# A DeepNorm decoder layer: SyncE's weight store ahead of the load four blocks on

## The diff under test

In `use_weights(n)` of SyncE the block that stores use n is moved from behind the call of `load(n + 4)` to ahead of it. The waits themselves are the same.

```diff
             def use_weights(n):
                 q = uses[n]
-                if n + NS - 1 < len(uses):
-                    load(n + NS - 1)
                 if q.stored:
                     w.wait_ge(q.sem, q.value)
                     w.wait_ge(copied(q.blk)[0], copied(q.blk)[1] - 16)
                     e.dma_start(out=wbf[q.blk], in_=wsl[q.slot][:]).then_inc(copied(q.blk)[0], 16)
+                if n + NS - 1 < len(uses):
+                    load(n + NS - 1)
```

## What the kernel has to compute

```python
p = einsum("bsd,dc->bsc", x, w_in)        # x: (4, 8192, 1024) float32
b_a, c_a, v_a, val_b, gate_b, g_a, g_b = split(p)
y_a = (b_a * causal_conv3(c_a * v_a)) @ w_out_a
u   = causal_conv31(val_b * sigmoid(gate_b)) + conv_b_bias
y_b = silu(layernorm(u)) @ w_out_b
mix = (sigmoid(g_a) * y_a + sigmoid(g_b) * y_b) @ w_o
x1  = layernorm(alpha * x + mix)
x2  = layernorm(alpha * x1 + square(relu(x1 @ w_up)) @ w_down)   # w_up: 1024x4096
```

## Where the time went without the edit

| what | value |
|---|---|
| time, median of 3 runs (lowest to highest) | 2387.88 us (2194.48 to 2505.93) |
| the profiled execution's own time | 2190.7 us |
| its span, slowest core (all cores) | 2189.2 us (2174.5 to 2189.2) |
| TensorE matmul busy | 2110.6 us, 96% |
| VectorE, ScalarE, GpSimd busy | 48%, 42%, 30% |
| DMA moved | 413.40 MB, mean 189 GB/s |
| `wsl<-wbf` loads on SyncE | 226 of 1024 KB, median 6.3 us to landing |
| `wbf<-wsl` stores on SyncE | 22 of 1024 KB, median 21.6 us to landing |
| chain that ended last | TensorE 80%, DMA 13%, of it `wbf<-wsl` 6% |

### Its profile

The page is one execution under the profiler, slowest core; times in us unless marked ns, Lnnn a source line. Parts: engine busy times, 40 slices in busy tenths (PEclk is TensorE's granted clock), DMA queues, the critical chain, the costliest instruction groups (busy, mean ns, idle before and its releaser), DMA issues.

```text
span 2189.2 us, 33633 instructions; the slowest of 8 cores (2174.5 to 2189.2 us)
## 1 busy us (share of the span) xinstructions
PE 2110.6 (96%) x11370; PEld 982.0 (45%) x11570; DVE 1060.5 (48%) x1453; ACT 908.6 (42%) x1442; POOL 645.8 (30%) x542
## 2 busy tenths in 40 slices
PE   6999999889999989999999999999999999999997
PEld 2444444334444434444444444444444444444456
DVE  2221363822356023732567547853686367743604
ACT  1111232354336514464335533562347334652473
POOL 1000040514414043505432234404450444040232
PEclk9999999999999999999999999999999999999999
DMA  9997859899767996677867667675768666646476
GB/s 158 140 157 134 206 146 213 210 210 175 220 198 186 211 230 192 196 201 162 268 199 183 188 194 210 177 193 178 204 174 215 180 189 181 180 143 183 147 214 207
DMA packets 114889, 413.40 MB, mean 189 GB/s; under 512 B 14624, under 2 KB 61984, under 8 KB 74784
## 3 DMA queue, kind: packets, MB, share of 16 engines
q1 hardware_dynamic: 90576, 310.49, 49.4%
q0 software_dynamic: 13776, 81.86, 23.1%
q10 hardware_dynamic: 10368, 18.88, 2.5%
HBM read 432.15 MB, written 58.79 MB: 224 GB/s over the span
## 4 chain that ended last, share of the span: by engine, by line
PE 80%; DMA 13%; issue 2%; DVE 2%; ACT 2%; POOL 1%; SPq 0%; ACTq 0%; DVEq 0%; POOLq 0%
PE ps L555 75%; DMA wbf<-wsl 6%; PE ps L603 4%; DMA wsl<-wblk 4%; DMA h<-wblk 1%; DMA u0d<-cvb 1%; DMA wsl<-wbf 1%; DMA apre<-xblk 1%; DVE sgt L1038 1%; POOL u L1246 0%; ACT tA L862 0%; POOL u L1243 0%; PE ps L613 0%; ACT res L820 0%; SPq L1336 0%
## 5 line engine op out<-in xcount | busy, mean ns | idle before, releaser
L555 PE MATMUL ps<-xbf,wsl 128*128 128x512 bf16 x2565 | 580.0, 380 | 14.1 <-DMA wsl<-wbf 7.7
L555 PE MATMUL ps<-bx,wsl 128*128 128x512 bf16 x2508 | 563.8, 380 | 12.4 <-DMA wsl<-wblk 6.1
L555 PE MATMUL ps<-h,wsl 128*128 128x512 bf16 (+1 forms) x2709 | 543.5, 360 | 13.2 <-DMA wsl<-wblk 10.2
L555 PEld LDWEIGHTS ps<-xbf,wsl 128*128 128x128 bf16 x2624 | 255.1, 98 | 319.4 <-issue 18.9
L555 PEld LDWEIGHTS ps<-h,wsl 128*128 128x128 bf16 x2752 | 269.3, 98 | 283.5 <-issue 15.4
L555 PEld LDWEIGHTS ps<-bx,wsl 128*128 128x128 bf16 x2560 | 249.7, 98 | 314.7 <-issue 18.4
L555 PE MATMUL ps<-xbf,h 128*128 128x512 bf16 x1001 | 224.2, 383 | 18.5 <-DMA h<-wblk 16.8
L1243 POOL TENSOR_TENSOR u<-u,mu 128x512 f32<-128x512 f32 x64 | 90.9, 1421 | 409.5 <-ACT mu L777 409.3
L990 DVE SCALAR_TENSOR_TENSOR u<-un,cwn_s,u 128x512 f32<-128x512 bf16 x224 | 192.5, 860 | 29.9 <-ACT u L760 9.2
L862 ACT ACTIVATE tA<-ps 128x512 f32<-128x512 f32 x256 | 151.5, 592 | 111.6 <-PE ps L555 85.9
L1055 DVE TENSOR_TENSOR tA<-ps,tA 128x512 f32<-128x512 f32 x128 | 87.0, 688 | 207.6 <-PE ps L555 188.9
(11 more groups left out here) (101 smaller groups left out, 1738.8 us busy)
## 6 DMA issues: line engine op xcount, KB each, us to landing
wsl<-wbf SPq DMA_DIRECT2D x226, 1024.0 KB, 6.3
wsl<-wblk POOLq DMA_DIRECT2D x38, 1024.0 KB, 16.8
rep<-u0d SPq DMA_DIRECT2D x256, 135.0 KB, 4.7
wbf<-wsl SPq DMA_DIRECT2D x22, 1024.0 KB, 21.6
yblk<-res ACTq DMA_DIRECT2D x56, 256.0 KB, 4.4
xbf<-xblk POOLq DMA_DIRECT2D x13, 1024.0 KB, 14.0
wbf<-wblk POOLq DMA_DIRECT2D x10, 1024.0 KB, 23.9
xft<-xblk POOLq DMA_DIRECT2D x32, 256.0 KB, 7.8
```

What stands on the lines that cost most here:

```text
L555: m = e.matmul(out, lhsT=l, rhs=r, start=start and k == 0, stop=stop and k == len(pairs) - 1)
```

## Forecast, written ahead of the run

The prediction took TensorE to bound the kernel, busy 2110.6 of 2189.2 us. Its sum, 2190.7 - 10 + 3, gave about 2184 us, between 2172 and 2202 us, with 0.94 for within 2%.

## On the chip

Change in run time: -0.3%.

The changed kernel took 2190.97 us, median of 10 runs (2188.03 to 2555.72), and the kernel before, in its ten runs, 2198.14 us (2193.39 to 2505.93). The ratio is 0.997, 95% interval 0.9958 to 0.9981: some 6.6 us (4.2 to 9.2). In each group of runs some are lengthened by a lower clock on one die and are left out of the ratios; the 2387.88 us in the first table was the median of three runs of which two were of that kind. In a later set of runs, with its own runs of the kernel before, the stores of the first pass alone in the new order brought less, 3.6 us between medians (second experiment).

A forecast was written before the change was run, and what follows sets the result against it.

The forecast's parts named there:

- the overlap: First-pass stores on SyncE: with the store ahead, two are in flight together; the load of 416.43 leaves some 10 us earlier.
- the 10 us: First pass: at most about 10 us come free, from a TensorE wait for a late load and a slower clock.
- the starting time: Whole kernel: 2190.7 us, the time from which the forecast's sum starts.
- the four of the first pass: Stores of S36, S37 and two w_o blocks: they form a ladder of loads and stores that the change shortens.
- the four of the third: Stores of DN4 to DN7: TensorE is busy 29.89 of 30 us while they run, so nothing to gain.
- one wait of 7.7 us: First pass: TensorE stood 7.7 us, once, for the load of 416.43 us, which should leave earlier.
- a slower clock: First pass, same window as that wait: granted clock 0.85, so one or two us more were lost.
- 3 us of 10, a third: Later float32 loads, waited for 16.3 us: TensorE reaches them earlier, giving back perhaps a third, 3 us in the sum.
- The other side: Earlier stores share engines with float32 loads, delaying waits some 3 us each, six times: about 2200 us; no own chance given.

The follow-up runs named there:

- second experiment: Changed kernel with the third pass's four stores put back behind the load, against the kernel before: ratio 0.9998 (0.997 to 1.0026), medians 2188.0 and 2191.6 us.

## Looking back

### Why the prediction was wrong: the overlap, the 10 us and the starting time

**The level.** The prediction said 2184 us, in 2172 to 2202, from the sum 2190.7 - 10 + 3; measured was 2190.97, where the kernel before took 2198.14 us. The first term failed: 2190.7 us is one profiled execution, faster than each of the ten timed runs of the kernel before (2193.39 us and up). In two later sets of runs the kernel before took 2191.6 and 2192.6 us; why it was slower beside the changed kernel is open. That the sum's net gain of 7 us comes near the measured 6.6 us (0.3%) is luck: by the means over all cores below, 6.3 us came free and 3.3 us were given back, 3.0 us net.

**Which stores.** It said that only stores followed four uses on by a load of SyncE could move, that the four of the first pass would count, and that the four of the third would bring nothing. Right: with the stores of the first pass alone in the new order, the stretch between the LayerNorm near 396 us and that near 518 us, in which these loads are needed, is 113.3 us against 120.0 and 120.4 before, and from the LayerNorm near 1008 us to the end all take 1181.0 to 1181.1 us, in either order.

**Why the loads leave earlier.** It said that "each goes out while the one before is in flight, so two overlap". That step is wrong as the reason. With the stores ahead of the loads but one wait more, so that no two are in flight together, the same stretch is 114.5 us, nearly the 113.8 us of the change. The main cause is the place in SyncE's queue. In the old order the store that the next load waits for is the last thing in the queue, behind a load of 1024 KB: on one core the middle steps from one such load to the next take 9.4 and 11.5 us, and the DMA engines are busy only 0.56 of 380 to 400 us. With the store in front, on the same core, the steps take 6.1 and 6.5 us, and the load behind it keeps the engines at 0.99. Over eight cores the means are 9.5 and 7.1 us. The Trainium skill, "DMA: Bandwidth & Descriptors", section "Queues, rings and completion order", has descriptors on each DMA engine consumed in the order of the ring, and the count that signals a DMA's end written only after that engine's earlier writes; by that, a store behind a load signals only after the load. The steps of 9.4 and 11.5 us with the load in front, 6.1 and 6.5 us without, agree with it.

**How much came free.** It took one wait of 7.7 us and a slower clock, 10 us in all, from one core's rows. This term was too large. In the same profile four cores of eight had that wait, up to 11.8 us, a fifth stood 8.7 us for a tile of VectorE, and the other three had these loads in time and lost 9.7 to 9.8 us one step later, to a float32 load. Over 16 cores of before and 24 of three kernels with the first-pass stores ahead, the stretch fell from 120.2 to 113.9 us: 6.3 us.

**How much was given back.** It said 3 us of 10, a third. The next stretch, to the LayerNorm near 575 us, grew from 57.9 to 59.8 us, and that from near 755 to near 825 us from 66.6 to 68.0 us (on single cores it is anything from 62.2 to 71.5, so the second is less sure): 3.3 of 6.3 us, about half. The net 3.0 us agrees better with the 3.6 us between medians that the first pass alone in the new order brought in a later set of runs than with the 6.6 us; what made the slowest core's time fall by more in the first set is open.

Where TensorE waits next is shown. In the changed kernel's chain of waits (core 1, 420 to 500 us: start, length, what) the store of the first `w_up` block is on the path, and a float32 load behind it:

```profile
...
426.15 42.88 DMA wbf<-wsl
...
469.57 13.80 DMA wsl<-wblk
...
483.61 16.55 PE ps L555 x65
```

Windows of the same core (length, busy times of the five engines, clock, DMA share, GB/s):

```profile
...
440.00:460.00 20.00, 20.00 (x95) 9.02 (x94) 6.40 (x13) 13.46 (x23) 0.00 (x0) 1.00 0.99 160
...
480.00:500.00 20.00, 16.39 (x65) 6.95 (x66) 0.00 (x0) 8.58 (x14) 1.58 (x3) 0.83 1.01 165
...
```

The DMA engines are busy all the time, at 160 to 165 GB/s, about half of the 309 GB/s that they moved at the same share in 380 to 400 us with the stores one by one, where GpSimd's float32 loads took 0.4% of their time; in 440 to 500 us here they took 70%. The slower clock is not simply gone either: it is 0.83 in 480 to 500 us here, and 0.83 to 0.91 in some 20 us between 460 and 500 us on six of the eight cores.

With the stores of the first four `w_up` blocks put off to the second pass, every wait for a load in these two stretches vanished (106.2 and 55.7 us on all cores, 11.1 us less in all), and the second pass lost more than that. With the stores kept and only the wait for them taken away, 2.6 us of the 11.1 came back. So mostly the stores themselves, beside the float32 loads, hold the first pass there. That it is their bytes, in engines that are busy all the time, is likely and not shown: their place in SyncE's queue was not varied.

**The other side.** Its strongest way to slower was that the earlier stores delay the float32 loads. The runs do not tell this from TensorE merely coming to those loads sooner; whichever it was, it took back about half of what came free and did not outweigh it.

### What to carry to other kernels

Where a queue waits for its own store to land before it issues more, put the store ahead of the load that may run meanwhile: what stands behind the awaited transfer fills the engines while its end is awaited. Before a wait on TensorE is counted as gain, look at the DMA share just behind it: here it was 0.98 to 1.01, and about half of the gain moved into later waits. Take the starting time from timed runs, and a term of a sum from all cores, not from the row of one.

### What the runs showed that was not expected

- The same 4 x 1024 KB stores, at the same place in the queue, made the two stretches 184.1 us when their source was DRAM and 170.4 us when it was an SBUF tile: 13.7 us apart, 3.4 us for each store.
- With the stores one by one, a store of 1024 KB went out near 392 us and the next, which waits for it to land, 6.1 us later; in the changed kernel one that went out near 426 us took 42.88 us to land. Float32 loads of GpSimd's queue shared the DMA engines there, and eight shifted copies stood ahead of it in SyncE's queue; what each of the two costs is open.
- Without the wait for these stores, the float32 loads go out sooner and the stores land later (63.2 to 69.2 us against 32.1 to 44.0 us on one core), and of GpSimd's 40.4 us of waiting on another core only 2.6 us showed in the mean of all cores.
